# Two runs of a block joined without a barrier, and weight tiles loaded in two halves of rows

## The edit

The first run and the middle run are put into one block, one after the other on each engine, and the barrier with its clearing of semaphores between them goes. In its place TensorE waits, before the first unit of the dilated attention, for the last evictions of PSUM banks 0 and 1, and before the second unit for those of banks 2 and 3; SyncE waits for the last low part of the first run before it loads the first tile of the middle run. The semaphores of both runs are cleared after the middle run.

Every weight tile, in all runs that use `SplitTiles`, is loaded by two transfers of four of its eight row blocks each (256 KB), with a semaphore for each; the second waits for its own half's low part. In tiles 16 to 28 of the middle run the splits on ScalarE and VectorE are made by the same halves, so that the first half can be split, and loaded anew, ahead of the second. In all other tiles the splits stay whole and wait for both halves.

```diff
--- before.py
+++ after.py
@@ -152,39 +152,61 @@
 
 
 
-    def __init__(self, core, stack, tiles, double=(), shares=None):
-        self.tiles, self.double = tiles, double
+    def __init__(self, core, stack, tiles, double=(), shares=None, halved=()):
+        self.tiles, self.double, self.halved = tiles, double, halved
         self.n = sum(n for n, _ in tiles)
         self.raw = shares.raw if shares else core.sb(stack, "w_raw", [P, KT, P])
         self.parts = shares.parts if shares else core.sb(stack, "w_parts", [P, 2, 2, KT, P], F32R)
-        self.loaded = core.sem("w_loaded")
+        self.loaded = [core.sem("w_loaded") for _ in range(2)]
         self.high = core.sem("w_high")
         self.low = core.sem("w_low")
         self.ahead, self.begun = False, 0
 
-    def load_tile(self, sp, view):
-        if isinstance(view, list):
-            for m, part in enumerate(view):
-                sp.dma_start(self.raw[:, :, 64 * m:64 * m + 64], part).then_inc(self.loaded, 16)
+
+
+    ROWS = (slice(0, KT // 2), slice(KT // 2, KT))
+
+    def semaphores(self):
+        return [*self.loaded, self.high, self.low]
+
+    def load_tile(self, sp, n, view):
+        for m, rows in enumerate(self.ROWS):
+            if n:
+                sp.wait_ge(self.low, 2 * (n - 1) + m + 1)
+            parts = view if isinstance(view, list) else [view]
+            for i, part in enumerate(parts):
+                cols = slice(64 * i, 64 * i + 64) if isinstance(view, list) else slice(0, P)
+                sp.dma_start(self.raw[:, rows, cols], part[:, rows, :]).then_inc(self.loaded[m], 16)
+
+    def wait_loaded(self, act, n, m):
+        act.wait_ge(self.loaded[m], 16 * (n + 1 + sum(1 for j in range(n + 1) if j in self.double)))
+
+    def split_high(self, act, i, u):
+        n = 2 * i + u
+        if n in self.halved:
+            for m, rows in enumerate(self.ROWS):
+                self.wait_loaded(act, n, m)
+                act.copy(self.parts[:, u, HI, rows, :], self.raw[:, rows, :]).then_inc(self.high, 1)
         else:
-            sp.dma_start(self.raw[:, :, :], view).then_inc(self.loaded, 16)
-
-    def split_high(self, act, i, u):
-
-        extra = 0
-        if isinstance(i, int):
-            extra = sum(1 for j in range(2 * i + u + 1) if j in self.double)
-        act.wait_ge(self.loaded, 16 * (2 * i + (u + 1 + extra)))
-        act.copy(self.parts[:, u, HI, :, :], self.raw[:, :, :]).then_inc(self.high, 1)
+            self.wait_loaded(act, n, 0)
+            self.wait_loaded(act, n, 1)
+            act.copy(self.parts[:, u, HI, :, :], self.raw[:, :, :]).then_inc(self.high, 2)
 
     def split_low(self, dve, i, u):
-        dve.wait_ge(self.high, 2 * i + (u + 1))
-        dve.tensor_tensor(self.parts[:, u, LO, :, :], self.raw[:, :, :],
-                          self.parts[:, u, HI, :, :].bitcast(F32), ALU.subtract).then_inc(self.low, 1)
+        n = 2 * i + u
+        if n in self.halved:
+            for m, rows in enumerate(self.ROWS):
+                dve.wait_ge(self.high, 2 * n + m + 1)
+                dve.tensor_tensor(self.parts[:, u, LO, rows, :], self.raw[:, rows, :],
+                                  self.parts[:, u, HI, rows, :].bitcast(F32), ALU.subtract).then_inc(self.low, 1)
+        else:
+            dve.wait_ge(self.high, 2 * n + 2)
+            dve.tensor_tensor(self.parts[:, u, LO, :, :], self.raw[:, :, :],
+                              self.parts[:, u, HI, :, :].bitcast(F32), ALU.subtract).then_inc(self.low, 2)
 
     def ahead_load(self, sp):
         self.ahead = True
-        self.load_tile(sp, self.tiles[0][1](0))
+        self.load_tile(sp, 0, self.tiles[0][1](0))
 
     def ahead_high(self, act):
         self.begun = 1
@@ -436,10 +458,8 @@
         for work in self.beside:
             work.sync_start(sp)
         for n in range(min(3, N)):
-            if n:
-                sp.wait_ge(w.low, n)
             if n or not w.ahead:
-                w.load_tile(sp, self.tiles[n].view)
+                w.load_tile(sp, n, self.tiles[n].view)
             if n == (1 if w.ahead else 0):
                 for work in self.beside:
                     work.sync(sp, -1)
@@ -447,10 +467,9 @@
             for work in self.beside:
                 work.sync(sp, s)
             if slot.last and slot.n + 3 < N:
-                sp.wait_ge(w.low, slot.n + 3)
-                w.load_tile(sp, self.tiles[slot.n + 3].view)
+                w.load_tile(sp, slot.n + 3, self.tiles[slot.n + 3].view)
         if self.ahead:
-            sp.wait_ge(w.low, N)
+            sp.wait_ge(w.low, 2 * N)
             self.ahead.ahead_load(sp)
         for work in self.beside:
             work.sync_end(sp)
@@ -464,7 +483,7 @@
                 work.tensor_before(pe, s)
             src = self.src if tile.src is None else tile.src
             if slot.h == 0:
-                pe.wait_ge(self.w.low, slot.n + 1)
+                pe.wait_ge(self.w.low, 2 * slot.n + 2)
                 if tile.needs:
                     pe.wait_ge(*tile.needs)
             if slot.prior:
@@ -545,14 +564,35 @@
             self.tiles[self.slots[s].n].remainder(pool, self, s)
 
 
-def run_dense(core, run):
+def run_dense(core, *runs):
+
 
     with core.nc.Block(no_gpsimd_drain=True) as block:
-        block.sync(run.sync)
-        block.tensor(run.tensor)
-        block.scalar(run.scalar)
-        block.vector(run.vector)
-        block.gpsimd(run.gpsimd)
+
+        @block.sync
+        def _(sp):
+            for run in runs:
+                run.sync(sp)
+
+        @block.tensor
+        def _(pe):
+            for run in runs:
+                run.tensor(pe)
+
+        @block.scalar
+        def _(act):
+            for run in runs:
+                run.scalar(act)
+
+        @block.vector
+        def _(dve):
+            for run in runs:
+                run.vector(dve)
+
+        @block.gpsimd
+        def _(pool):
+            for run in runs:
+                run.gpsimd(pool)
 
 
 class FirstNorm(Beside):
@@ -1003,12 +1043,18 @@
 
 
 
-    def __init__(self, core, stack, units, ident, p, pT, w):
+    def __init__(self, core, stack, units, ident, p, pT, w, before):
         super().__init__(core, stack, units, ident, p, pT, (0, 2), 4, (6, 7), lag=2)
-        self.w = w
+        self.w, self.before = w, before
         assert self.n % 3 == 0
 
+    def evicted(self, engine, banks):
+
+        for b in banks:
+            engine.wait_ge(self.before.free[b], max(slot.prior + 1 for slot in self.before.slots if slot.bank == b))
+
     def sync_start(self, sp):
+        sp.wait_ge(self.before.w.low, 2 * len(self.before.tiles))
         self.w.ahead_load(sp)
 
     def sync(self, sp, s):
@@ -1016,7 +1062,10 @@
             sp.wait_ge(self.stored, self.n)
 
     def tensor_start(self, pe):
+        self.evicted(pe, (0, 1))
         for u in range(self.n + self.lag + 1):
+            if u == 1:
+                self.evicted(pe, (2, 3))
             super().tensor(pe, u)
         pe.wait_ge(self.maxed, self.n)
 
@@ -2974,7 +3023,8 @@
         sums = core.sb(stack, "sums", [P, 96])
         stat = core.sb(stack, "mem_stat", [P, 4])
         middle = Middle(core, A, const, cols, x1, mergedT, hT, later, stack)
-        w_middle = SplitTiles(core, stack, [(len(middle.tiles), lambda j: middle.tiles[0].view)], shares=w)
+        w_middle = SplitTiles(core, stack, [(len(middle.tiles), lambda j: middle.tiles[0].view)], shares=w,
+                              halved=range(16, 29))
         oT = x1[:, 0:6, :].rearrange("p (g c) s -> p g c s", g=3)
         v = mergedT[:, 0:6, :].rearrange("p a b -> p (a b)").rearrange("p (t g d) -> p t g d", t=TT, g=3)
         with ExitStack() as qkv_stack:
@@ -3020,19 +3070,17 @@
                                x1[:, 5, :].rearrange("p (a b) -> p a b", a=2), (4, 5)),
                         eps=eps[:, 0:1], crossed=True)
             turns.follow(run, values)
-            run_dense(core, run)
-            core.clear_semaphores(keep=[w_middle.loaded, w_middle.high, w_middle.low])
             dilated = DilatedAttention(core, qkv_stack, window_units(qkT, v, oT, table, table16, maxima, sums), ident,
                                        [core.over("p", [P, 4, 256], parts_at + 4096 * i)[:, :, :] for i in range(3)],
                                        [core.over("pT", [P, 1024], parts_at + 12288)[:, :],
-                                        core.sb(qkv_stack, "pT", [P, 1024])[:, :]], w_middle)
+                                        core.sb(qkv_stack, "pT", [P, 1024])[:, :]], w_middle, run)
 
         gate_tile = lambda b, j: w_in[:, :, j * P + 5888 + D * b:(j + 1) * P + 5888 + D * b]
         order = (1, 2, 0)
         w_gates = SplitTiles(core, stack, [(24, lambda n: gate_tile(order[0], 0))], shares=w)
         middle.prepare(w_middle, dilated, maxima, sums, oT, ybT, stat, w_gates)
-        run_dense(core, middle.run)
-        core.clear_semaphores(keep=[w_gates.loaded, w_gates.high, w_gates.low])
```

(2 more changed lines are left out.)

## The program it belongs to

```python
def dilated_window_attention(q, k, v, bias_table, dilation, win_steps):
    ...
    scores = jnp.einsum('bnqhd,bnkhd->bnhqk', qb, kb) * (hd ** -0.5)
    scores = jnp.where(valid[None, :, None], scores + bias[None, None], -1e30)
    m = jnp.max(scores, axis=-1, keepdims=True)
    p = jnp.exp(scores - m)
    l = jnp.sum(p, axis=-1)
    o = jnp.einsum('bnhqk,bnkhd->bnqhd', p, vb)
    ...
# IN_SIZES: widths of the parts of x @ w_in; MEM_LEN = 256; M_HEADS = 4; M_HEAD_DIM = 128
# memory branch: softmax(norm(q) norm(k)^T) v, with k, v = rms_norm(mem) @ m_w_kv
```

## The kernel as it stood

| | |
|---|---|
| time, median of 3 runs | 1837.5 us (1837.18 to 1840.32) |
| profiled execution's own time, and its span | 1840.56 us, 1838.8 us |
| granted TensorE clock, mean | 0.979 |
| TensorE matmul busy | 1759.5 us (96%) |
| VectorE / ScalarE / GpSimd busy | 913.3 (50%) / 654.2 (36%) / 245.8 us (13%) |
| `split_high`, ScalarE, one tile 128x1024 | 104 times, mean 1042 ns |
| `split_low`, VectorE, one tile 128x1024 | 104 times, mean 1265 ns |
| loads of `w_raw` from `w_in`, 512 KB each | 94, median 4.0 us from issue to landing |
| loads of `w_raw` from `m_w_kv`, 512 KB each | 8, median 3.7 us |

### Profiler output for the unedited kernel

The page is one execution under the profiler, slowest core; times in us unless marked ns, Lnnn a source line. Parts: engine busy times, 40 slices in busy tenths (PEclk is TensorE's granted clock), DMA queues, the critical chain, the costliest instruction groups (busy, mean ns, idle before and its releaser), DMA issues. The chain is left out here.

```text
span 1838.8 us, 22261 instructions
## 1 busy us (share of the span) xinstructions
PE 1759.5 (96%) x8828; PEld 1427.0 (78%) x8828; DVE 913.3 (50%) x1507; ACT 654.2 (36%) x1207; POOL 245.8 (13%) x412
## 2 busy tenths in 40 slices
PE   6999989899999899999999999799899999999998
PEld 5788867788887788778888788688787777777787
DVE  5118887645333665474223322267242454656764
ACT  5223337612143333472212211232313363434631
POOL 3001210188701100000000000382000000000000
PEclk9999998999999999999999999899899999999999
DMA  4121100236323210211111111142433101011042
GB/s 139 55 67 46 46 12 13 88 104 191 95 71 110 69 46 24 70 34 44 52 52 54 41 41 49 65 164 84 123 58 106 35 27 32 24 35 47 23 138 103
DMA packets 146577, 123.07 MB, mean 67 GB/s; under 512 B 8859, under 2 KB 132106, under 8 KB 145802
## 3 DMA queue, kind: packets, MB, share of 16 engines
q1 hardware_dynamic: 146474, 121.65, 21.9%
HBM read 108.37 MB, written 13.26 MB: 66 GB/s over the span
## 5 line engine op out<-in xcount | busy, mean ns | idle before, releaser
L81 PE MATMUL psum<-hT,w_parts 128*128 128x512 f32 x3360 | 801.6, 395 | 20.9 <-DVE w_parts L182 10.0
L81 PEld LDWEIGHTS psum<-hT,w_parts 128*128 128x128 f32 x3360 | 634.0, 190 | 159.8 <-issue 14.3
L182 DVE TENSOR_TENSOR w_parts<-w_raw,w_parts 128x1024 fp32r<-128x1024 f32 x104 | 131.6, 1265 | 477.6 <-ACT w_parts L178 477.4
L81 PE MATMUL psum<-h2T,w_parts 128*128 128x512 f32 x1248 | 300.4, 397 | 5.0 <-PEq L1984 5.0
L81 PEld LDWEIGHTS psum<-h2T,w_parts 128*128 128x128 f32 x1248 | 233.6, 190 | 54.4 <-issue 6.8
L1394 ACT ACTIVATE gate<-psum,cols 128x512 f32<-128x512 f32 x48 | 33.1, 689 | 293.4 <-PE psum L81 293.3
L81 PE MATMUL psum<-y_high,wp_parts 128*128 128x512 f32 x384 | 128.5, 395 | 0.3 <-DVE ya_low L1452 0.3
L178 ACT CAST w_parts<-w_raw 128x1024 fp32r<-128x1024 f32 x104 | 108.3, 1042 | 44.2 <-DMA w_raw<-w_in 27.8
L81 PEld LDWEIGHTS psum<-y_high,wp_parts 128*128 128x128 f32 x384 | 72.0, 188 | 18.3 <-DVE ya_low L1452 1.5
L244 PE MATMUL psum<-w_parts,y_parts 128*128 128x512 f32 x360 | 82.6, 390 | 0.6 <-DVE w_parts L225 0.6
L385 DVE RECIPROCAL x<-x 128x512 f32<-128x512 f32 x24 | 80.3, 3346 | 2.3 <-ACT x L375 2.1
(11 more groups left out here) (362 smaller groups left out, 2235.8 us busy)
## 6 DMA issues: line engine op xcount, KB each, us to landing
w_raw<-w_in SPq DMA_DIRECT2D x94, 512.0 KB, 4.0
middle_a<-ada_w SPq DMA_DIRECT2D x32, 384.0 KB, 3.7
w_raw<-w_out SPq DMA_DIRECT2D x16, 512.0 KB, 4.3
qkT<-x SPq DMA_DIRECT2D x8, 512.0 KB, 8.2
w_raw<-m_w_kv SPq DMA_DIRECT2D x8, 512.0 KB, 3.7
base<-x SPq DMA_DIRECT2D x8, 512.0 KB, 4.2
x_kept<-x_ring SPq DMA_DIRECT2D x8, 512.0 KB, 2.8
base<-x_kept SPq DMA_DIRECT2D x8, 512.0 KB, 3.6
```

Source lines behind the costliest of these rows:

```text
L81: last = pe.matmul(out, lhs(a, k), rhs(b, k), start=(k == 0 and n == 0), stop=(k == depth - 1 and n == 2))
L182: dve.tensor_tensor(self.parts[:, u, LO, :, :], self.raw[:, :, :], self.parts[:, u, HI, :, :].bitcast(F32), ALU.subtract).then_inc(self.lo ...
```

## Timing with the edit

Run time stayed within half a per cent, down by 0.23%.

| | before | after |
|---|---|---|
| time, median | 1838.55 us (17 runs) | 1834.29 us (17 runs) |
| ratio, 95% interval | | 0.9977 (0.997 to 0.9984) |
| profiled execution's own time, span | 1840.56, 1838.8 us | 1834.85, 1833.0 us |
| granted TensorE clock, mean | 0.979 | 0.981 |

The change makes the kernel 4.3 us faster (2.9 to 5.5 us by the interval), not the 7.2 us of the prediction.

What follows compares the result with a forecast made beforehand. TensorE, busy for 96% of the span, was taken to set the end, so only its idle time could be won: 1837.5 - 3.0 (barrier) - 4.2 (short tiles) = 1830.3 us, range 1827.5 to 1834.0 us.

Steps and rivals of the forecast that it cites:

- Step 1: Weight tiles outside the short tiles: the second load costs SyncE one more 0.37 us issue, ahead of need, put at nothing.
- Step 2: Between first and middle run: without the barrier VectorE takes first maxima at 275.85 instead of 278.81 us, saving 3.0 us.
- Step 3: Short tiles, TensorE's three waits for the low part: half splits let it start 1.4 us sooner each, 4.2 us in all.
- The rival with which the prediction closed: All some 100 tiles: two 256 KB transfers land 0.4 us later than one, about 1870 us; little weight, slower given 0.04.

## Review

### Why the prediction was right on the direction and wrong on the size

The prediction was 1830.3 us: 7.2 us under the first 1837.5 us of the kernel before (3 runs), and 8.25 us under the 1838.55 us of all its 17 runs. The time was 1834.29 us, faster by 4.3 us (2.9 to 5.5 us) and 0.29 us outside the range of 1827.5 to 1834.0 us. Of the 4 us between forecast and time, 1.05 us are this shift of the starting point.

The main cause of the measured outcome is this: the half splits of the short tiles make the whole gain, 6.6 us when made alone; the half load of one tile elsewhere takes some of it back, 3.3 us in the traces and 1.5 to 3.7 us in repeated times; and the removal of the barrier, which was to bring 3.0 us, brings nothing that repeated times show. So two terms of the sum failed, the load put at nothing and the 3.0 us of the barrier, and the third, 4.2 us, was too small and hid part of it.

**Step 1: a second load for each tile, outside the short tiles, costs nothing.** This step failed; the prediction gave it no cost because each load is a tile ahead of need, and did not look at what else is on the queue. The load of the middle run's tile 1 stands right ahead of the two tables from which the weights are made that join the three groups of the dilated attention, and TensorE waits for these tables. With that tile loaded by two transfers the last table landed 8.8 us after its issue, against 6.9 us before; TensorE waited 4.84 instead of 2.47 us for the tables' first product and then ran its 24 matmuls in 5.33 instead of 4.47 us, since the granted clock of the stretch was lower (0.76 of full speed instead of 0.88, with 1.2 GHz for 6.8 instead of 3.4 us). In all, the stage from 345 to 364 us grew by 3.3 us. It grew by 3.3 us as well with the barrier kept and all tiles in halves (wait 4.94 us), and in none of the five other traces: with only tiles 0 and 1 put back to whole loads, and all others in halves, the wait was 2.46 us again and the kernel took 0.9968 of the time before, against 0.9977 for the change. With no tile but 16 to 28 in halves it took 0.9969, so the halves of all tiles but these and 0 and 1 cost nothing that shows. These two differences are 1.7 and 1.5 us, less than the intervals can tell apart. With the barrier kept, halving every tile's load took 0.9984, and halving only tiles 16 to 28 0.9964; that is 3.7 us (0.0020 of 1838). So the place and the 3.3 us are shown by the traces, two with a halved tile 1 against six without; in repeated times the cost is of that order and no more exact.

The DMA records show the form that it takes. Behind a whole tile the packets of the table `places` took 243 to 248 ns and started within 2.3 to 2.8 us; behind two halves they took 353 to 363 ns and started over 5.1 us, and the transfers that follow the tables had begun 2 us before the last of those packets started. So, by these records, the tables shared the DMA engines with transfers that nobody was waiting for, some of whose packets started ahead of the last ones of the tables. The Trainium skill, in "DMA: Bandwidth & Descriptors", section "Two DMAs through the same engine are not ordered", says that nothing orders transfers across the 16 engines; the 2 us of overlap agree. Why this happens behind two transfers of 256 KB and not behind one of 512 KB, no run here shows.

**Step 2: removing the barrier saves 3.0 us.** This step failed as well: the gain is there where the barrier was, and it is gone at the end. From the last eviction of the first run to the first maxima of the dilated attention it was 3.14 us less, and the stage from 262 to 300 us became shorter by 2.5 to 3.1 us in each of the three pairs of kernels that differ in the barrier alone. The first scores were made while VectorE still worked on the last head tile, as predicted. Over the whole program the removal taken alone measured 1.0009 (1.0001 to 1.0018); with halves in tiles 16 to 28 alone it turned 0.9964 into 0.9969, and with halves in all tiles 0.9984 into 0.9977. The mean of the three is 0.0002 slower, 0.4 us, where 3.0 us faster would be -0.0016. The traces show two places that give part of it back. The barrier behind the middle run, where the semaphores of both runs are now cleared, held TensorE 3.3 us in the four traces of joined runs (both in one block, no barrier between) and 2.9 to 3.0 us in the four others. And in the second block TensorE waited for a round trip of `ssm_u` through memory: 1.1, 1.2, 1.8 and 1.8 us with joined runs; nothing, nothing, nothing and 0.8 us with the barrier. The trace of the change and then that of the kernel before, from the waits of TensorE (total us, times, longest):

```profile
PE psum L81 <- PEq L61: 3.3, 1, 3.3
PE psum L2289 <- DMA ssm_U<-u_scratch: 1.1, 1, 1.1
```

```profile
PE psum L81 <- PEq L61: 2.9, 1, 2.9
```

Together these are some 1.5 us of the 2.9. What takes the rest, and whether the round trip is slower because the runs are joined or by chance in four traces, stays open. A single trace settles no 3 us here: two traces of the kernel before have spans 5.0 us apart.

**Step 3: the half splits of the short tiles save 1.4 us at each of three waits, 4.2 us in all.** The place was right and the waits did shrink, but by less than forecast; that the gain was larger all the same is luck, from a term that the prediction did not have, the clock. By itself, with the barrier kept and all other tiles whole, loading and splitting tiles 16 to 28 by halves took 0.9964 (0.9952 to 0.9977) of the time, 6.6 us less. The waits gave less than forecast: TensorE's wait for the low part at three places fell from 3.1 to 2.2 us, 3.1 to 2.2 us and 2.3 to 1.3 us, and all its waits in the stretch from 9.4 to 7.2 us. Of the 1.4 us for each wait, 0.9 us came: VectorE now begins the low part right behind its product, 0.9 us sooner against it than before. The other 0.5 us did not come. The forecast had the low part of the tile ahead done 0.5 us sooner by its halves; but TensorE began that tile 0.56 us sooner than before at a point where it was already 0.64 us ahead, so nothing was gained, and VectorE's product ended no sooner either. (The first half of the buffer did come free 0.5 us sooner.) ScalarE could not begin its first half earlier, since it is at the squares of a head tile until then. And VectorE's first half took 1.37 us, twice its usual 0.68 us, while GpSimd worked beside it:

```profile
575.87 1.29 POOL L378 TENSOR_TENSOR sq_parts<-roots,sq_parts 128x512 fp32r<-128x512 f32 x1 [4.64 <-ACT sq_parts L371]
576.34 1.37 DVE L200 TENSOR_TENSOR w_parts<-w_raw,w_parts 128x512 fp32r<-128x512 f32 x1 [9.59 <-ACT w_parts L189]
```

These lines are of the kernel with all tiles in halves and the barrier kept; the same pair of halves takes 1.97 us together after the change, and a pair at 546.76 us, where GpSimd does nothing, 1.29 us. The order of the two matters. Wherever the first half took 1.37 us, GpSimd had begun first, by 0.47 us. At the next tile it began behind VectorE, whose half then kept its 0.68 us beside it, and GpSimd's instruction took 1.13 us instead of 1.05 us in the trace before:

```profile
579.10 1.28 DVE L200 TENSOR_TENSOR w_parts<-w_raw,w_parts 128x512 fp32r<-128x512 f32 x2
579.84 1.13 POOL L378 TENSOR_TENSOR sq_parts<-roots,sq_parts 128x256 fp32r<-128x256 f32 x1 [5.86 <-ACT sq_parts L371]
```

The Trainium skill, in "GPSIMD Engine Reference", "Specifications", says that GpSimd shares its SBUF interfaces with VectorE, with contention for VectorE instructions that have two SBUF inputs. This is such an instruction, and the trace agrees where GpSimd began first, with 1.37 instead of 0.68 us.

The clock gave more than the waits. Before, the granted clock fell to 1.2 GHz behind each of the three waits, in every one of the three traces whose short tiles are whole. With half splits it fell behind one of them at most (once in three traces, not at all in two). The 18 matmuls behind the second wait take 5.98 us where it fell (before) and 4.38 us where it did not (after), so each time that the clock stays at 2.4 GHz is worth 1.6 us. After the change it stayed up twice: 3.2 us of clock, 2.8 us at the three waits and 0.4 us at one for an eviction, less 0.3 us by which four short waits grew, are 6.1 us, and this stage became shorter by 6.1 us. In the two traces where the clock stayed up at all three waits it became shorter by 7.8 us.

**The rival with which the prediction closed** was that two transfers land later than one, and it gave that 40 us or nothing. It did not come true in its own terms. ScalarE began to split tile 1 3.8 and 3.9 us after the first issue where it came by two transfers, and 4.2 to 4.4 us after the issue where it came by one; around the short tile at 575 us the split of the last part began 3.86 us after the first issue, against 3.85 us before. What landed later was the tables behind that tile on the queue.

The sum of the stages, as the trace before and the trace after have it: -2.8 us at the barrier, +3.3 us at the join's tables, -6.1 us at the short tiles, about -0.5 us just behind them, +0.4 us at the later barrier and +1.1 us at the round trip, -4.6 us in all, beside the measured -4.3 us. That they are so close is partly luck: the two traces differ by 5.7 us from end to end, since the stretches of low clock fell elsewhere too. By repeated times the sum is -6.6 us for the halves of tiles 16 to 28, +1.5 to +3.7 us for the halves of the other tiles and about nothing for the barrier. The kernel that keeps the barrier and has halves in tiles 16 to 28 alone is at least as fast as the whole change, within the intervals (0.9964 beside 0.9977).

### What to carry to other kernels

Before a transfer is split, look at what stands behind it on the same queue: a split that costs its own consumer nothing can delay the next one, here by 3.3 us. Split only where the wait is. A wait of TensorE can cost twice, once as idle time and once as matmuls at half clock behind it, so price it from a row at either clock. And a local gain of 3 us in a program of 1838 us must be sought in repeated times, with the part undone alone, since it may be given back stages later.

### What the runs showed of the hardware that was not expected

- Two transfers of 256 KB instead of one of 512 KB ahead of a table on the queue made its 6192-byte packets take 353 to 363 ns instead of 243 to 248 ns, and the burst's last table land 1.6 to 2.1 us later after its issue (8.8 and 8.9 against 6.8 to 7.2 us).
- The granted clock behind the short tiles' waits: TensorE waited 3.1, 3.1 and 2.3 us and the clock fell behind each; it waited 2.2, 2.2 and 1.3 us and the clock stayed at full speed behind two of the three or all.
- A half split on VectorE (subtraction of 128x512, both inputs in SBUF) took 1.37 us where a GpSimd product had begun 0.47 us before it, and 0.68 us alone; it also took 0.68 us where GpSimd began behind it or within 0.02 us of it, and then GpSimd's product of 128x256 took 1.06 to 1.29 us instead of 1.05 us.
